# Hybrid decoder layer: recurrence steps of VectorE placed behind later weight units, and the attention projection's wait split

## Chip, cores and metric

One NeuronCore of a Trainium2 chip runs the whole kernel. The metric is the device time of one execution in microseconds, lower is better. Times inside a profile are counted from the first instruction of the profiled execution.

## What is computed

Two layers of a decoder trunk on 256 tokens of width 1024, all in float32. What matters of the reference:

```python
proj = rmsnorm(x, norm1) @ w_in          # [q | k | v | u | g | merge gates], 8704 columns
q, k = apply_rope(q), apply_rope(k)      # 24 heads of 64 each
attn = three dilated windows, softmax over log-sum-exp of the three groups
u_conv = causal conv of width 4 over u
rec = rg_lru(u_conv, ...)                # a = exp(log_a); b = sqrt(-expm1(2 log_a)) * (i * u_conv)
                                         # h[t] = a[t] * h[t-1] + b[t]
lru_out = gelu(g) * rec
mixed = gate0 * (attn @ w_proj_attn) + gate1 * (lru_out @ w_proj_lru)
x = x + mixed @ w_out
x = x + moe_ffn(rmsnorm(x, norm2))       # top-1 of 4 groups, top-2 of 4 experts, 16 experts
```

After the second layer a last rmsnorm follows.

## The kernel before

Every weight comes in units of 128 x 2048 float32 (1 MB). A layer has 44 units for the projections (W_UNITS) and 96 for the experts. A projection unit u lands in one of three raw slots (SyncE's queue, L278), ScalarE rounds it to a high half (`split_w`, L340), VectorE makes the low half as the difference (L642), and TensorE takes three products per tile: high with high, low with high, high with low (L1077 to L1079 where tokens are the rows of the output, L1096 to L1098 where features are). SyncE fetches the next unit into a raw slot once VectorE has made the low half of the unit in it (`low_ready`). ScalarE may overwrite a high slot once TensorE has ended the unit three before (`w_used`).

The order of a layer's units is fixed by GROUP_KINDS: u (units 0 to 3), q (4 to 9), k (10 to 15), v (16 to 21), g (22 to 25), m (26 to 33), pl (34 to 37, projection of the recurrent branch), pa (38 and 39, projection of the attention), wo (40 to 43). Each engine walks through the same list of steps. In the loops of ScalarE and VectorE the split of unit u stands first and then the other work of step p = u - 1, where p counts the units that TensorE has ended. All waits are in program order on each engine, so what stands behind a waiting instruction waits too.

Work that goes beside the units:

- Rotation. At the end of each q or k group (p = 6, 8, 10 and 12, 14, 16) VectorE rotates both token tiles out of PSUM (L798 to L807, a tile at a time). TensorE transposes tile 0 behind the unit of step p + 1 and tile 1 behind that of p + 2 (L1320, it waits for `rot_ready`), and ScalarE copies each to qT or kT (L470). A transpose also waits for the copy before it (`qkT_ready`).
- Recurrence. The gates are made at p = 5 to 8. At p = 9 ScalarE makes decay and tanh (L452, L455), and VectorE the gated input (L812). At p = 11 VectorE squares the decay into s1 (L818) and makes the argument of the square root in s2 (L819, releases `v_ready`). At p = 12 ScalarE takes the square root (L461, waits for `v_ready`, releases `root_ready`). At p = 13 VectorE multiplies (L823) and runs eight scans of 128 x 256 (L825, `rec_ready`). rec is first read at p = 24. The exponentials of the attention, which use s3 again, begin at p = 22.
- Attention. Heads 0 to 7 go beside the units from 22 on. Behind the units of steps 26, 30, 34 and 38 TensorE makes the products of probabilities and values for two heads each (L1337); ScalarE copies the high half (L483) and VectorE the low half (L840, `aT_low`) of that chunk of aT. There are four chunks, and the last is made right before the first pa unit. VectorE's read of the last pl group (L834) stands ahead of its L840.
- The pa units run through `feat_unit` with four k tiles. Before each of the two, TensorE waits for all four chunks:

```python
elif kind == "pa":
    eng.wait_ge(aT_low, l * 4 + 4)
    ins = feat_unit(u % SLOTS, aT_h, aT_l, pair[b], 4)
```

- Behind the first pa unit VectorE reads its result (L897, L900), ScalarE and VectorE make the two halves of mixed (L529, L905, `mix_low`), and the wo units wait for them. Router and experts follow. The expert stage reads its units from a ring of 12, whose fetches wait until TensorE has used the unit before in that place (`unit_used`, and `w_used` for the first ones); the first six are fetched when the last scores and the last products of the attention are done.

Of the kernel before, what the change touches and what calls it, by code (L numbers as in the profile page):

```python
# [44 lines left out]
SLOTS = 3  # L45
# [52 lines left out]
def build(nc, stream, x, small, blockdiag, norm_rows, tables, masks, out):  # L98
# [5 lines left out]
    with ctx:  # L104
# [76 lines left out]
        aT_h, aT_l = (a[:, :].rearrange("p (c n) -> p c n", c=4) for a in (att_h, att_l))  # L181
# [7 lines left out]
        pair = [ctx.enter_context(nc.psum_tensor(f"pair{b}", [P, 1024], f32)) for b in range(2)]  # L189
# [141 lines left out]
        def _(act_eng):  # L331
            eng = act_eng
# [58 lines left out]
            for l in range(LAYERS):  # L391
# [18 lines left out]
                for u in range(3, W_UNITS + 1):  # L410
                    if u < W_UNITS and u - 2 not in PA_STEPS:
                        split_w(l, u)
                    for p in ([u - 1] if u < W_UNITS else [W_UNITS - 1, W_UNITS]):
                        i = GROUP_END.get(p)
                        kind = GROUP_KINDS[i] if i is not None else None
                        b = None if i is None else i % 2
                        done = None if i is None else l * W_UNITS + (p + SLOTS)
                        if kind == "u":
# [6 lines left out]
                            for c in range(4):  # L425
                                ins = nc.scalar.activation(conv[:, c0 + c, :], pair[b][:, c * S:(c + 1) * S],
                                                           ACT.Identity,
                                                           scale=cur[:, C_CW + 24 + c0 + c:C_CW + 25 + c0 + c],
                                                           bias=cur[:, C_CB + c0 + c:C_CB + c0 + c + 1])
# [16 lines left out]
                        if p == 9:  # L446
# [4 lines left out]
                            for c in range(8):  # L451
# [3 lines left out]
                                nc.scalar.activation(rg[:, c, :], rg[:, c, :], ACT.Tanh,  # L455
                                                     scale=sp[:, 7, c:c + 1], bias=sp[:, 7, c:c + 1]
                                                     ).then_inc(t_ready, 1)
                        if p == 12:

                            eng.wait_ge(v_ready, l + 1)  # L460
                            nc.scalar.activation(s2[:, :], s2[:, :], ACT.Sqrt, scale=0.25).then_inc(root_ready, 1)  # L461
# [18 lines left out]
                        if p in PV_STEPS:  # L480
                            c = PV_STEPS[p]
# [13 lines left out]
                        if kind == "m":  # L495
# [4 lines left out]
                            for c in range(4):  # L500
                                cc = 4 * (n % 2) + c
                                bm = C_BM + (8 if n < 2 else 0) + cc
                                ins = nc.scalar.activation(dst[:, cc * S:(cc + 1) * S],
                                                           pair[b][:, c * S:(c + 1) * S], ACT.Tanh, scale=0.5,
                                                           bias=cur[:, bm:bm + 1])
# [123 lines left out]
        def _(dve_eng):  # L629
            eng = dve_eng  # L630
# [75 lines left out]
            for l in range(LAYERS):  # L706
# [54 lines left out]
                for u in range(3, W_UNITS + 1):  # L761
                    if u < W_UNITS and u - 2 not in PA_STEPS:
                        split_w(l, u)
                    for p in ([u - 1] if u < W_UNITS else [W_UNITS - 1, W_UNITS]):
                        i = GROUP_END.get(p)
                        kind = GROUP_KINDS[i] if i is not None else None
                        b = None if i is None else i % 2
                        done = None if i is None else l * W_UNITS + (p + SLOTS)
                        if kind == "u":
# [3 lines left out]
                            for tap in range(2, -1, -1):  # L773
                                for c in range(4 * i, 4 * i + 4):
                                    w = cur[:, C_CW + 8 * tap + c:C_CW + 8 * tap + c + 1]
                                    ins = nc.vector.scalar_tensor_tensor(conv[:, c, :], upad[:, c, tap:tap + S], w,
                                                                         conv[:, c, :], ALU.mult, ALU.add)
# [36 lines left out]
                        if p == 11:  # L814

                            eng.wait_ge(decay_ready, l * 8 + 8)
                            eng.wait_ge(t_ready, l * 8 + 8)
                            chain.link(nc.vector.tensor_tensor(s1[:, :], s0[:, 0:2048], s0[:, 0:2048], ALU.mult))  # L818
                            nc.vector.scalar_tensor_tensor(s2[:, :], s1[:, :], 1.0, s2[:, :], ALU.add, ALU.mult  # L819
                                                           ).then_inc(v_ready, 1)  # L820
                        if p == 13:
                            eng.wait_ge(root_ready, l + 1)
                            chain.link(nc.vector.tensor_tensor(s3[:, :], s3[:, :], s2[:, :], ALU.mult))  # L823
                            for c in range(8):
                                nc.vector.tensor_tensor_scan(rec[:, c * S:(c + 1) * S], decay[:, c, :],  # L825
                                                             s3[:, c * S:(c + 1) * S], 0.0, ALU.mult, ALU.add
                                                             ).then_inc(rec_ready, 1)
# [9 lines left out]
                        if p in PV_STEPS:  # L837
                            c = PV_STEPS[p]
# [220 lines left out]
        def _(pe_eng):  # L1059
            eng = pe_eng  # L1060
# [9 lines left out]
            def tok_unit(slot, xh, xl, outs, k0, start, stop, tile0=None, between={}):  # L1070

                for t in range(len(outs)):
                    for k in range(4):
                        if t == 1 and k in between:
                            between[k]()
                        w = slice(k * 512, (k + 1) * 512)
                        mm(outs[t], xh(k0 + k, t), high[:, slot, w], start=start and k == 0, stop=False)  # L1077
                        mm(outs[t], xh(k0 + k, t), low[:, slot, w], start=False, stop=False)  # L1078
                        ins = mm(outs[t], xl(k0 + k, t), high[:, slot, w], start=False, stop=stop and k == 3)  # L1079
                    if tile0 is not None and t == 0:  # L1080
                        ins.then_inc(tile0, 1)
                return ins

            def feat_unit(slot, xh, xl, out, ktiles, first_of=None, between=None):

                width = UCOL // ktiles
                for f in range(width // P):
                    if f and between is not None:
                        between()
                    o = out[:, f * S:(f + 1) * S]  # L1090
                    for k in range(ktiles):
                        if first_of is not None and f == 0 and k % 2 == 0:

                            eng.wait_ge(hT_low, first_of * 8 + k + 2)
                        w = slice(k * width + f * P, k * width + (f + 1) * P)
                        mm(o, high[:, slot, w], xh[:, k, :], start=k == 0, stop=False)  # L1096
                        mm(o, high[:, slot, w], xl[:, k, :], start=False, stop=False)  # L1097
                        ins = mm(o, low[:, slot, w], xh[:, k, :], start=False, stop=k == ktiles - 1)  # L1098
                return ins
# [125 lines left out]
            for l in range(LAYERS):  # L1225
# [3 lines left out]
                for t in range(NT):  # L1229
                    eng.wait_ge(xn_ready, l * 2 + t + 1)  # L1230
                    for c in range(8):
                        col = (c % 4) * S + t * P
                        ins = nc.tensor.transpose(pair[c // 4][:, col:col + P], xn[:, t, c * P:(c + 1) * P],
                                                  ident[:, :])
                        if t == NT - 1 and c % 2:
                            ins.then_inc(xT_done, 1)
                for i in range(NG):
                    kind, b = GROUP_KINDS[i], i % 2
# [5 lines left out]
                    if 0 <= head < HEADS:  # L1244
# [7 lines left out]
                        for t, g in ((1, 0), (1, 2), (1, 1), (0, 2), (0, 0), (0, 1)):  # L1252
                            c = 4 * g + head // 2
# [3 lines left out]
                            ins = mm(pS[:, col:col + w], qT[hp, c, t * P:(t + 1) * P], kT[hp, c, 0:w],  # L1257
                                     start=True, stop=True)
                        ins.then_inc(qk_done, 1)
                    for n in range(GROUP_UNITS[i]):  # L1260
                        u = GROUP_START[i] + n
# [12 lines left out]
                        if kind in ("u", "g", "m"):  # L1274
                            ins = feat_unit(u % SLOTS, hT_h, hT_l, outs[n], KD, l if u == 0 else None, mid)
                        elif kind in ("q", "k", "v"):
                            ins = tok_unit(u % SLOTS, lambda k, t: hT_h[:, k, t * P:(t + 1) * P],
                                           lambda k, t: hT_l[:, k, t * P:(t + 1) * P], outs, 4 * n, n == 0, last)
                        elif kind == "pl":
                            if n == 0:  # L1280
                                eng.wait_ge(lT_low, l * 2 + 2)
                            ins = feat_unit(u % SLOTS, lT_h, lT_l, outs[n], KD, None, mid)
                        elif kind == "pa":
                            eng.wait_ge(aT_low, l * 4 + 4)
                            ins = feat_unit(u % SLOTS, aT_h, aT_l, pair[b], 4)
                        else:
                            eng.wait_ge(mix_low, l * 2 + n + 1)
                            end = u == W_UNITS - 1
                            ins = tok_unit(u % SLOTS, lambda k, t: hT_h[:, k, t * P:(t + 1) * P],
                                           lambda k, t: hT_l[:, k, t * P:(t + 1) * P], outs, 4 * n, n == 0, last,  # L1290
                                           wo_tile0 if end else None,
                                           {2: lambda: transpose_tile(l, 0), 3: lambda: route_first(l)} if end else {})
                        ins.then_inc(w_used, 1)
                        p = u + 1
# [17 lines left out]
                        for tile in range(NT):  # L1312
                            j = GROUP_END.get(p - 1 - tile)
                            if j is not None and GROUP_KINDS[j] in "qk":
# [4 lines left out]
                                for c in range(4):  # L1319
                                    ins = nc.tensor.transpose(  # L1320
                                        pO[:, c * P:(c + 1) * P],
                                        v[:, 0, 512 + 512 * tile + c * P:512 + 512 * tile + (c + 1) * P],
                                        ident[:, :])
                                ins.then_inc(rotT_done, 1)
                        if p in PV_STEPS:
                            c = PV_STEPS[p]
# [6 lines left out]
                            for kb in range(2):  # L1333
                                for g in range(GROUPS):
                                    for a in range(2):
                                        h = 2 * c + a
                                        ins = mm(pO[a * HD:(a + 1) * HD, kb * P:S],  # L1337
                                                 v[:, kb, g * 512 + h * HD:g * 512 + (h + 1) * HD],
                                                 pT[:, a, (3 * g + 2 * kb) * P:(3 * g + 2 + kb) * P],
                                                 start=kb == 0 and g == 0, stop=kb == 1 and g == GROUPS - 1)  # L1340
# [140 lines left out]
```

## Time and profile before

| | |
|---|---|
| median of three runs | 1138.37 us (1138.28 to 1138.46) |
| the profiled execution | 1136.71 us |
| its span, first to last instruction | 1134.9 us |
| TensorE busy | 1096.0 us, 97% |
| weight loads of TensorE | 787.4 us, 69% |
| VectorE busy | 531.3 us, 47% |
| ScalarE busy | 395.1 us, 35% |
| mean granted clock of TensorE | 0.976 |
| read from memory | 299.33 MB, 265 GB/s over the span |

PE is TensorE's matmuls, PEld its weight loads, DVE is VectorE, ACT ScalarE, POOL GpSimd, SP SyncE. L818 is line 818 of the kernel. In a timeline, the bracket at the end of a row holds how long the engine sat idle before it and what ended that. The granted clock is a share of 2.4 GHz; 0.5 is 1.2 GHz. Matmuls overlap: a matmul's start to the start of the next is less than its duration.

### The profile page before, as it was taken

Reading aid. Unit: us, or ns where it says so; the run is one execution under the profiler, and the core shown is the slowest. Engines: PE = TensorE matmul, PEld = TensorE weight load, DVE = VectorE, ACT = ScalarE, POOL = GpSimd, SP = SyncE. Lnnn points to the kernel's source line nnn. Section 1 sums busy time; section 2 is a strip of 40 time slices with the busy share of each in tenths; the row PEclk is TensorE's granted clock in tenths of the full one; section 3 lists DMA queues with packets and bytes.
Section 4 is the critical chain, followed back from the end, with each engine's and each line's share of the span. In section 5 each row is a group of like instructions: output and inputs, shape, how many; then the busy total and the mean of one; then the engine's idle time right before and its main releaser. Section 6 shows DMA issues by size and latency. Waiting matters only on the chain.

```text
span 1134.9 us, 16066 instructions
## 1 busy us (share of the span) xinstructions
PE 1096.0 (97%) x6506; PEld 787.4 (69%) x6506; DVE 531.3 (47%) x757; ACT 395.1 (35%) x516; POOL 10.6 (1%) x27
## 2 busy tenths in 40 slices
PE   7999899999989999999899989999999999999996
PEld 7987789998874444444498868999988644444443
DVE  5759757856741111111267695586666411111112
ACT  5575346555321111111155743475543111111111
POOL 0000000000000000000000000000000000000000
PEclk8999999999989999999989999999999699999999
DMA  8444443445459999999754345434383699999994
GB/s 331 152 146 148 185 150 148 149 149 234 193 223 361 424 422 421 422 422 422 323 186 169 129 148 195 146 134 144 129 331 131 251 402 422 422 422 422 422 421 164
DMA packets 42677, 301.14 MB, mean 265 GB/s; under 512 B 4736, under 2 KB 5376, under 8 KB 6528
## 3 DMA queue, kind: packets, MB, share of 16 engines
q1 hardware_dynamic: 41184, 296.06, 65.9%
q10 hardware_dynamic: 1440, 4.33, 1.0%
q8 instruction: 38, 0.62, 0.2%
q14 instruction: 15, 0.12, 0.0%
HBM read 299.33 MB, written 1.05 MB: 265 GB/s over the span
## 4 chain that ended last, share of the span: by engine, by line
PE 86%; DVE 7%; ACT 3%; issue 2%; DMA 1%; SPq 0%; POOL 0%; ACTq 0%; POOLq 0%; DVEq 0%
PE pS L1184 30%; PE pair L1096 7%; PE pair L1097 7%; PE pair L1098 7%; PE pair L1077 5%; PE pair L1079 5%; PE pair L1078 5%; PE pS L1119 3%; PE pO L1119 3%; PE pS L1257 2%; PE pair L1108 2%; DVE low L642 2%; PE pair L1109 1%; PE pS L1269 1%; ACT high L340 1%
## 5 line engine op out<-in xcount | busy, mean ns | idle before, releaser
L642 DVE TENSOR_TENSOR low<-raws,high 128x2048 fp32r<-128x2048 f32 x88 | 200.7, 2289 | 123.7 <-ACT high L340 123.7
L340 ACT ACTIVATE high<-raws 128x2048 fp32r<-128x2048 f32 x88 | 168.2, 1915 | 44.0 <-PE pair L1098 24.6
L1184 PE MATMUL pS<-wide,s 128*64 128x512 f32 x768 | 171.0, 594 | 0.0
L1096 PE MATMUL pair<-act_h,high 128*128 128x256 f32 x512 | 148.5, 290 | 5.1 <-DVE act_l L727 5.1
L1097 PE MATMUL pair<-act_l,high 128*128 128x256 f32 x512 | 145.9, 285 | 0.0
L1098 PE MATMUL pair<-act_h,low 128*128 128x256 f32 x512 | 145.8, 285 | 0.0
L1077 PE MATMUL pair<-high,act_h 128*128 128x512 f32 x352 | 142.1, 404 | 0.5 <-DVE act_l L905 0.5
L1079 PE MATMUL pair<-high,act_l 128*128 128x512 f32 x352 | 138.3, 393 | 0.0
L1078 PE MATMUL pair<-low,act_h 128*128 128x512 f32 x352 | 138.1, 392 | 0.0
L1184 PEld LDWEIGHTS pS<-wide,s 128*64 128x64 f32 x768 | 53.7, 137 | 101.7 <-issue 100.5
L1184 PE MATMUL pS<-raws,s 128*64 128x512 f32 x384 | 118.6, 609 | 0.0
L1096 PEld LDWEIGHTS pair<-act_h,high 128*128 128x128 f32 x512 | 99.2, 194 | 7.2 <-DVE low L642 4.6
L1097 PEld LDWEIGHTS pair<-act_l,high 128*128 128x128 f32 x512 | 99.3, 194 | 0.0
L1098 PEld LDWEIGHTS pair<-act_h,low 128*128 128x128 f32 x512 | 99.2, 194 | 0.0
L1184 PEld LDWEIGHTS pS<-raws,s 128*64 128x64 f32 x384 | 35.1, 141 | 70.7 <-issue 70.5
L1079 PEld LDWEIGHTS pair<-high,act_l 128*128 128x128 f32 x352 | 66.7, 189 | 14.6
L1077 PEld LDWEIGHTS pair<-high,act_h 128*128 128x128 f32 x352 | 67.0, 190 | 13.6 <-issue 0.8
L1078 PEld LDWEIGHTS pair<-low,act_h 128*128 128x128 f32 x352 | 66.9, 190 | 12.9
L694 DVE SCALAR_TENSOR_TENSOR lru_l<-pS,ws,lru_h 128x512 fp32r<-128x512 f32 x32 | 24.0, 751 | 101.3 <-ACT lru_h L376 101.3
L675 DVE SCALAR_TENSOR_TENSOR s<-s,pS 128x512 f32<-128x512 f32 x16 | 11.0, 688 | 121.4 <-ACT s L366 121.4
L376 ACT ACTIVATE lru_h<-pS,ws 128x512 fp32r<-128x512 f32 x32 | 22.0, 687 | 119.7 <-PE pS L1184 119.7
L359 ACT ACTIVATE s<-pS 128x512 f32<-128x512 f32 x18 | 10.8, 598 | 146.0 <-PE pS L1119 146.0
(215 smaller groups left out, 1689.2 us busy)
## 6 DMA issues: line engine op xcount, KB each, us to landing
raws<-stream SPq DMA_DIRECT2D x136, 1024.0 KB, 5.3
wide<-stream SPq DMA_DIRECT2D x96, 1024.0 KB, 13.1
v<-stream SPq DMA_DIRECT2D x16, 1024.0 KB, 13.8
at<-stream SPq DMA_DIRECT2D x16, 1024.0 KB, 11.6
s<-stream SPq DMA_DIRECT2D x16, 1024.0 KB, 13.5
at<-blockdiag ACTq DMA_DIRECT2D x2, 1024.0 KB, 5.8
v<-norm_rows ACTq DMA_DIRECT2D x3, 512.0 KB, 5.8
xs<-x_in SPq DMA_DIRECT2D x2, 512.0 KB, 4.7
```

The costliest lines, as they stand in the source:

```text
L340: nc.scalar.activation(high[:, s, :], raws[:, s, :], ACT.Copy).then_inc(high_ready, 1)
L642: nc.vector.tensor_tensor(low[:, s, :], raws[:, s, :], high[:, s, :].bitcast(f32), ALU.subtract).then_inc(low_ready, 1)
L694: nc.vector.scalar_tensor_tensor(y_l[:, cols], bank[1 + half], ws[:, 0:1], y_h[:, cols].bitcast(f32), ALU.mult, ALU.subtract).then_inc([fl ...
L1077: mm(outs[t], xh(k0 + k, t), high[:, slot, w], start=start and k == 0, stop=False)
L1078: mm(outs[t], xh(k0 + k, t), low[:, slot, w], start=False, stop=False)
L1079: ins = mm(outs[t], xl(k0 + k, t), high[:, slot, w], start=False, stop=stop and k == 3)
L1096: mm(o, high[:, slot, w], xh[:, k, :], start=k == 0, stop=False)
L1097: mm(o, high[:, slot, w], xl[:, k, :], start=False, stop=False)
L1098: ins = mm(o, low[:, slot, w], xh[:, k, :], start=False, stop=k == ktiles - 1)
L1108: mm(pair[t][:, cols], pt_01[:, t * P:(t + 1) * P], y_h[:, cols], start=False, stop=False)
L1119: ins = mm(bank[2 + half][:, (c % 4) * P:(c % 4 + 1) * P], part[:, t, c * P:(c + 1) * P], pe_01[:, t, :], start=n == 0, stop=n == 3)
L1184: ins = mm(out[rows, :], x[:, k0 + k, rows], ring[2 * j + a][:, k * 512:(k + 1) * 512], start=start and k == 0, stop=stop and k == 3)
```

## The change

VectorE's L819 moves from step p = 11 to 13, its L823 from 13 to 17, and the eight scans from 13 to 18 (channels 0 to 3) and 19 (4 to 7). ScalarE's square root moves from p = 12 to 14. Before a pa unit TensorE waits for three chunks of aT, and for the fourth within the first feature tile, ahead of the tenth matmul.

```diff
@@ ScalarE
-                        if p == 12:
+                        if p == 14:
 
                             eng.wait_ge(v_ready, l + 1)
                             nc.scalar.activation(s2[:, :], s2[:, :], ACT.Sqrt, scale=0.25).then_inc(root_ready, 1)
@@ VectorE
                             eng.wait_ge(decay_ready, l * 8 + 8)
                             eng.wait_ge(t_ready, l * 8 + 8)
                             chain.link(nc.vector.tensor_tensor(s1[:, :], s0[:, 0:2048], s0[:, 0:2048], ALU.mult))
+                        if p == 13:
                             nc.vector.scalar_tensor_tensor(s2[:, :], s1[:, :], 1.0, s2[:, :], ALU.add, ALU.mult
                                                            ).then_inc(v_ready, 1)
-                        if p == 13:
+                        if p == 17:
                             eng.wait_ge(root_ready, l + 1)
                             chain.link(nc.vector.tensor_tensor(s3[:, :], s3[:, :], s2[:, :], ALU.mult))
-                            for c in range(8):
+                        if p in (18, 19):
+                            for c in range(4 * (p - 18), 4 * (p - 18) + 4):
                                 nc.vector.tensor_tensor_scan(rec[:, c * S:(c + 1) * S], decay[:, c, :],
                                                              s3[:, c * S:(c + 1) * S], 0.0, ALU.mult, ALU.add
                                                              ).then_inc(rec_ready, 1)
@@ TensorE
-            def feat_unit(slot, xh, xl, out, ktiles, first_of=None, between=None):
+            def feat_unit(slot, xh, xl, out, ktiles, first_of=None, between=None, last_low=None):
@@
                             eng.wait_ge(hT_low, first_of * 8 + k + 2)
+                        if last_low is not None and f == 0 and k == ktiles - 1:
+                            eng.wait_ge(aT_low, last_low)
@@
                         elif kind == "pa":
-                            eng.wait_ge(aT_low, l * 4 + 4)
-                            ins = feat_unit(u % SLOTS, aT_h, aT_l, pair[b], 4)
+                            eng.wait_ge(aT_low, l * 4 + 3)
+                            ins = feat_unit(u % SLOTS, aT_h, aT_l, pair[b], 4, None, None, l * 4 + 4)
```

## Rows read from the trace of the kernel before

**Rows 1.** The page: busy us, shares of the chain that ended last, DMA issues.
```profile
PE 1096.0 (97%) x6506; PEld 787.4 (69%) x6506; DVE 531.3 (47%) x757; ACT 395.1 (35%) x516; POOL 10.6 (1%) x27
...
PE 86%; DVE 7%; ACT 3%; issue 2%; DMA 1%; SPq 0%; POOL 0%; ACTq 0%; POOLq 0%; DVEq 0%
...
raws<-stream SPq DMA_DIRECT2D x136, 1024.0 KB, 5.3
```

**Rows 2.** Waits of the whole span: total us, times, longest us.
```profile
PE pO L1320 <- DVE v L807: 8.6, 4, 3.4
...
PE pair L1096 <- DVE att_l L840: 3.9, 2, 1.9
...
ACT high L340 <- DMA raws<-stream: 3.7, 1, 3.7
```

**Rows 3.** Timeline of PE: start us, us, instruction, [idle before, releaser].
```profile
95.13 0.60 PE L1320 MATMUL pO<-ident,v 128*128 128x128 f32 x4
...
102.13 0.66 PE L1320 MATMUL pO<-ident,v 128*128 128x128 f32 x4 [0.93 <-DVE v L807]
...
117.56 1.11 PE L1320 MATMUL pO<-ident,v 128*128 128x128 f32 x4 [3.39 <-DVE v L807]
...
677.13 1.04 PE L1320 MATMUL pO<-ident,v 128*128 128x128 f32 x4 [3.39 <-DVE v L807]
```

**Rows 4.** Windows: us, busy us (count) PE PEld DVE ACT POOL, PEclk, DMA, GB/s.
```profile
95.48:125.45 29.97, 25.65 (x115) 20.70 (x114) 28.30 (x33) 11.41 (x9) 0.00 (x0) 0.94 0.43 161
71.58:77.50 5.92, 5.92 (x32) 4.90 (x30) 5.16 (x7) 5.92 (x11) 0.00 (x0) 1.00 0.29 123
...
117.50:121.00 3.50, 3.44 (x11) 2.91 (x12) 3.40 (x6) 2.29 (x2) 0.00 (x0) 0.52 0.63 262
...
655.03:685.09 30.06, 25.74 (x115) 20.69 (x114) 28.32 (x33) 11.40 (x9) 0.00 (x0) 0.94 0.45 165
```

**Rows 5.** Timeline of DVE, 91 to 116 us.
```profile
91.07 2.29 DVE L642 TENSOR_TENSOR low<-raws,high 128x2048 fp32r<-128x2048 f32 x1
93.27 2.28 DVE L818 TENSOR_TENSOR s<-s 128x2048 f32<-128x2048 f32 x1
95.59 2.29 DVE L819 SCALAR_TENSOR_TENSOR s<-s 128x2048 f32<-128x2048 f32 x1
...
100.00 0.68 DVE L798 TENSOR_TENSOR v<-pair,cos 128x512 f32<-128x512 f32 x1
...
106.25 2.28 DVE L823 TENSOR_TENSOR s<-s 128x2048 f32<-128x2048 f32 x1
108.57 4.76 DVE L825 TENSOR_TENSOR_SCAN s<-s 128x256 f32<-128x256 f32 x8
...
115.44 0.68 DVE L798 TENSOR_TENSOR v<-pair,cos 128x512 f32<-128x512 f32 x1
```

**Rows 6.** Timeline of ACT at the square root.
```profile
97.91 1.92 ACT L461 ACTIVATE s<-s 128x2048 f32<-128x2048 f32 x1 [4.37 <-DVE s L819]
```

**Rows 7.** Timeline of DVE in the v units.
```profile
134.09 2.29 DVE L642 TENSOR_TENSOR low<-raws,high 128x2048 fp32r<-128x2048 f32 x1 [2.45 <-ACT high L340]
140.50 2.29 DVE L642 TENSOR_TENSOR low<-raws,high 128x2048 fp32r<-128x2048 f32 x1 [4.12 <-ACT high L340]
```

**Rows 8.** Timeline of PE at the first pa unit, its first and tenth matmul.
```profile
283.11 0.36 PE L1096 MATMUL pair<-att_h,high 128*128 128x256 f32 x1 [1.93 <-DVE att_l L840]
...
284.25 0.28 PE L1096 MATMUL pair<-att_h,high 128*128 128x256 f32 x1
```

**Rows 9.** Timeline of DVE ahead of it.
```profile
282.55 0.41 DVE L840 TENSOR_TENSOR att_l<-pO,att_h 128x256 fp32r<-128x256 f32 x1
```

**Rows 10.** Windows, in the expert stage; columns as in rows 4.
```profile
400.00:430.00 30.00, 30.00 (x158) 13.31 (x154) 4.38 (x9) 3.44 (x6) 0.00 (x0) 1.00 1.01 422
```

**Rows 11.** Windows, same work in both layers' router stages; columns as in rows 4.
```profile
322.51:341.46 18.95, 16.09 (x78) 12.03 (x78) 8.66 (x44) 2.51 (x7) 0.41 (x1) 0.73 0.63 265
882.20:901.60 19.40, 19.01 (x78) 15.05 (x78) 8.74 (x44) 2.51 (x7) 0.41 (x1) 0.56 0.62 259
```

## The prediction

> **What bounds the kernel now.** The page comes first: TensorE is busy 97% of a span of 1134.9 us, and the chain that ended last runs through it for 86%, but VectorE has 7% of that chain and ScalarE 3% [rows 1]. So the kernel is TensorE's, with places in which another engine leads. The list of waits says which: TensorE's transposes of rotated q and k (L1320) waited 8.6 us for VectorE's L807, in four waits, the longest 3.4; the first matmul of the attention projection waited 3.9 us for L840, in two; the splits of weights (L340, L642) waited on DMA only once in the whole run, at its start [rows 2]. The timeline puts the four: 0.93 us before the transposes at 102.13 and 3.39 us before those at 117.56 (and the same again in the second layer, 559.57 us later: 677.13) [rows 3]. The windows show what it costs: four units with their transposes (12 to 15), from 95.48 to 125.45, took 29.97 us, where an undisturbed one takes 5.92 (71.58 to 77.50). In the 3.5 us after the long wait the granted clock was 0.52, almost wholly at the lower level (1.2 GHz); TensorE had sat idle for 3.39 us before it fell [rows 3, 4].
>
> Why VectorE is late is in its own timeline, which has no idle time from 91.07 on: a split, L818 and L819, a split, the rotation of k1 (100.00 to 104.05), a split, L823, eight scans (108.57 to 113.33), a split, and only then the rotation of k2 at 115.44 [rows 5]. Unit 13, whose end that rotation waits for, had begun right behind the transposes at 102.13 and so had ended near 108.0. The scans stand in its way, and no one needs the scans before step p = 24.
>
> **Recurrence steps.** The same instructions run with the same shapes: 2.28 us for L818, 2.29 for L819, 2.28 for L823, 4.76 for eight scans [rows 5]. Nothing is removed; 2.2 us move from p = 11 to 13 and 7.0 from p = 13 to 17, 18 and 19. I lay VectorE's order out anew with the start-to-start steps of these rows: split 2.2, L818 2.3 with its link, L819 2.2, rotation 4.05 (its first tile is done after 2.07).
> - Split of unit 12 at 91.07, L818 at 93.27, split 13 at 95.6, rotation of k1 at 97.8. Its first tile is done at 99.9. TensorE reaches the transposes at 95.13 + 5.93 = 101.06. Spare: 1.2 us, so the wait of 0.93 goes.
> - Split 14 at 101.85, L819 at 104.05, split 15 at 106.3, rotation of k2 at 108.5 (its unit ends near 107). First tile done at 110.6; TensorE comes at 101.06 + 2 x 5.93 = 112.9. Spare: 2.3 us, so the wait of 3.39 goes, and the half clock behind it.
> - Rotation of k3 follows the end of unit 15 at 118.9 and is done with its first tile at 121.0; TensorE comes at 124.8.
> The stretch becomes 4 x 5.93 = 23.72 us. Gain in the first layer: 29.97 - 23.72 = 6.25 us. Of that the two waits are 0.93 + 3.39 = 4.3, the rest (1.9) is half clock and restart. The second layer's stretch is 30.06 [rows 4], gain 6.35.
>
> What was put later must fit. ScalarE's square root moves to p = 14. It waits for L819, which ends near 106.3, behind its split of unit 15 (done near 104.1) and the load of its table, and ends at 108.3; in the trace it sat 4.37 us in this wait [rows 6]. Behind it in ScalarE's queue stand the copy of k1's second tile, transposed by TensorE at 107.0, and the split of unit 16. TensorE asks for that copy before the transposes at 112.9: 4 us spare. VectorE wants high 16 at 112.5, and it is done near 110.7. From p = 17 on the steps last 5.4 to 5.9 us on TensorE and hold, for VectorE, one split of 2.3 and one of L823 (2.3), four scans (2.4), four scans. That is at most 4.7, and these steps show idle times of 2.45 and 4.12 us before the splits [rows 7]. The two halves of unit u may be made from the end of unit u - 3 on, take 1.9 + 2.3 = 4.2 us, and are read two units (10.9 us) after that: a spare of 6.6 us, so even 2.4 us of delay are not seen. I cost this at nothing; without that cover it would be 7 us a layer. SP's fetches into the three raw slots are released by these splits. In the v units they are asked for up to 2.4 us later than now against the splits around them, and land in some 5.3 us [rows 1], before ScalarE's turn; that there was only one wait on DMA in the run speaks of margin [rows 2]. POOL is not touched. rec is first read at p = 24, some 30 us after p = 19.
>
> **Projection.** TensorE waited 1.93 us before 283.11, and was let go by L840, which ended at 282.96 [rows 8, 9]. Now it waits for three chunks, which are ready since p = 34, and runs k = 0 to 2 of the first feature tile: nine matmuls, 0.20 + 8 x 0.118 = 1.14 us [rows 8]. They fit between the end of the attention products near 281.0 and 283.1. The tenth waits as the first did, until 283.11. The wait shrinks to about 0.8, and the restart after it costs perhaps 0.08 again. Gain: 1.06 to 1.14, I take 1.1 in each layer. L834 and the split before L840 are not moved, so L840 is no earlier. What follows (L897, L900, mix_low) hangs on the end of this unit and moves with it. Bounds: 0 (if the chain behind took it up elsewhere) and 1.14.
>
> **Sum.** 6.25 + 6.35 + 1.1 + 1.1 = 14.8 us. Behind the attention every later stage starts from a TensorE event: the ring's fetches wait for units used, the splits for w_used. The expert stage runs its DMA at a share of 1.01 [rows 10], but its requests come with TensorE's progress, so it moves as a whole. The profiled execution took 1136.71 us (span 1134.9), so 1121.9 for it. The median of the runs is 1138.37, 1.66 us more; the gain is a difference and is taken off it: **1123.6 us**.
>
> **The clock elsewhere.** This is the one thing the sum can't fix. In the router stage the clock was lower in the second layer than in the first: 0.56 against 0.73 over the same stretch of work, and yet the stretch took 19.40 us against 18.95 [rows 11]. So the same instructions met the half clock at different places, at a cost of 0.45 us, since much of it lay in waits. When the whole program moves up by 7 and then 15 us, such stretches may begin and end elsewhere. The bound from rows: a stretch like the one at 117.5 costs 3.5 x (1 - 0.52) = 1.7 us where TensorE has no wait to hide it, either way. The Trainium skill has a rule that speaks to this (TensorE: Matmul & The Clock Gate, Part 1: the HAM clock gate): the window in which activity is judged is free-running and doesn't start with the kernel's own events. By that rule a shift alone can add or remove such a stretch; the row of the two layers agrees that equal work meets different clocks. By the first rows alone the sum is 1123.6; with one stretch more or fewer in each layer it would be 1127.0 or 1120.2.
>
> **Rivals.** By 0.2%, 2.3 us, is meant about what a measurement of this kernel can tell from no change.
> - *The half clock falls otherwise* in the router, the expert entry or the second layer's entry, by one or two such stretches: 1120.2 to 1127.0. For it: rows 11. Against: only 0.45 us came of it there. Chance 0.18.
> - *VectorE is still late in part.* The spare of 1.2 us before k1 and 2.3 us before k2 is worked out from steps; if L819 and the square root delay splits 15 and 16 more than I lay out, a wait of some 2 us a layer stays: 1123.6 + 4 = 1127.6. For it: VectorE has no idle time there. Chance 0.09.
> - *The expert stream takes it back.* DMA is full there [rows 10]; if its start didn't move, the gain of a layer would be lost in its last pair, both layers: about 1138, no change. Against: its fetches wait for TensorE's units. With it goes the case that the change does nothing at L1320, and only the projection's 2.2 us are left (1136.2), which is also within 0.2%. Chance 0.04 together.
> - *Slower: the moved steps make low halves late.* L823 and the scans stand ahead of the splits of units 19 to 21. If the two units of lead were used up, VectorE's 7.0 us would stand whole before those units, with a half clock of 1.7 behind one: 8.7 lost against 7.4 won a layer, so 1138.37 + 2 x 1.3 = 1141. It decides from the point where a split comes over 6.6 us late; the idle times of rows 7 speak against it. Chance 0.03.
>
> **How the numbers follow.** My forecast has 0.66, with a range of its own of 1122 to 1125.5 (from the projection's bounds and half a stretch of clock). With the first two rivals 0.93 ends faster by more than 0.2%, 0.04 within it, 0.03 slower. The range of 1120.5 to 1127.6 takes in the clock's cases and the partial wait, and leaves out under 0.2.
>
> **What would show it.** Right: L807 is gone from TensorE's waits; the stretch of the four k units from unit 12 on takes 23.7 us at clock 1.00; ScalarE's L461 waits about 1 us instead of 4.4; L823 and the scans stand between splits in the v units, with idle time left before each split; the wait before L1096 or its k = 3 is about 0.8 us and twice in all; DVE busy time is the same. Wrong: a wait of L1077 on L642 in the v units, of L1320 on ScalarE's L470, a wait of over 1.5 us in the projection, or a router stage of another length at another clock.

## The result, and the profile after

The changed kernel took 1119.76 us in the median of four executions (1117.81 to 1120.76). The kernel before took 1138.41 beside it (four executions, 1138.28 to 1138.82). The ratio is 0.983, 95% interval 0.982 to 0.985: faster by 18.7 us, where 14.8 was forecast. The profiled execution took 1120.76 us, its span is 1118.9; against the profiled execution of before that is 16.0 us less.

The page of the changed kernel, busy time and the chain that ended last, answers to [rows 1]:

```profile
PE 1089.4 (97%) x6506; PEld 781.9 (70%) x6506; DVE 531.3 (47%) x757; ACT 395.4 (35%) x516; POOL 10.7 (1%) x27
...
PE 94%; DVE 3%; issue 1%; ACT 1%; DMA 1%; SPq 0%; POOL 0%; ACTq 0%; POOLq 0%; DVEq 0%
```

VectorE does the same 757 instructions in the same 531.3 us, but its part of the chain fell from 7% to 3%, and TensorE's rose from 86% to 94%. That is what moving work off the path looks like: none of VectorE's instructions became shorter.

The three largest waits of TensorE's matmuls in the changed kernel and the one for the fourth chunk (total us, times, longest), against [rows 2]:

```profile
PE pair L1100 <- DVE act_l L727: 4.9, 2, 4.2
PE pO L1356 <- DVE sel L993: 4.0, 2, 2.2
PE pair L1112 <- DVE lru_l L694: 3.4, 2, 1.7
...
PE pair L1100 <- DVE att_l L842: 1.2, 2, 0.6
```

The transposes (now L1324) stand nowhere in the list of waits; their 8.6 us are gone. The projection's wait for the fourth chunk (now L842) fell from 3.9 to 1.2 us.

Windows of the units 12 to 15 in both layers, columns as in [rows 4]:

```profile
94.71:118.40 23.69, 23.69 (x115) 19.59 (x114) 21.46 (x24) 12.70 (x10) 0.00 (x0) 1.00 0.57 210
646.49:670.19 23.70, 23.70 (x114) 19.60 (x113) 22.01 (x23) 12.71 (x10) 0.00 (x0) 1.00 0.57 210
```

23.69 us, against 29.97 and 30.06 before, and 23.72 forecast. The clock is 1.00 throughout, TensorE is busy for the whole stretch.

VectorE's timeline from 90 to 136 us, against [rows 5] and [rows 7], and ScalarE's square root, against [rows 6]:

```profile
92.53 2.29 DVE L818 TENSOR_TENSOR s<-s 128x2048 f32<-128x2048 f32 x1
...
97.06 0.69 DVE L798 TENSOR_TENSOR v<-pair,cos 128x512 f32<-128x512 f32 x1
...
103.31 2.28 DVE L820 SCALAR_TENSOR_TENSOR s<-s 128x2048 f32<-128x2048 f32 x1
105.51 2.28 DVE L642 TENSOR_TENSOR low<-raws,high 128x2048 fp32r<-128x2048 f32 x1
107.71 0.68 DVE L798 TENSOR_TENSOR v<-pair,cos 128x512 f32<-128x512 f32 x1
...
124.52 2.29 DVE L824 TENSOR_TENSOR s<-s 128x2048 f32<-128x2048 f32 x1
127.14 2.29 DVE L642 TENSOR_TENSOR low<-raws,high 128x2048 fp32r<-128x2048 f32 x1 [0.34 <-ACT high L340]
129.35 2.43 DVE L827 TENSOR_TENSOR_SCAN s<-s 128x256 f32<-128x256 f32 x4
133.45 2.29 DVE L642 TENSOR_TENSOR low<-raws,high 128x2048 fp32r<-128x2048 f32 x1 [1.68 <-ACT high L340]
```

```profile
105.62 1.92 ACT L461 ACTIVATE s<-s 128x2048 f32<-128x2048 f32 x1 [0.98 <-DVE s L820]
```

This execution began its layer 0.74 us earlier than the other (its L818 starts at 92.53, not 93.27). With that taken off, the layout made ahead holds to 0.1 us: k1's rotation at 97.06 (97.8 forecast), L819 (now L820) at 103.31 (104.05), k2's rotation at 107.71 (108.5). Idle times of 0.34 and 1.68 us are left before two of the splits between the moved steps; the split behind the last four scans (138.04) has none before it, and TensorE waits for none of them. ScalarE waited 0.98 us for its square root, not 4.37.

The matmuls of the first pa unit around its tenth, against [rows 8], and the last matmul of the second pa unit, in the changed kernel and in the kernel before:

```profile
275.15 0.28 PE L1102 MATMUL pair<-att_h,low 128*128 128x256 f32 x1
276.01 0.39 PE L1100 MATMUL pair<-att_h,high 128*128 128x256 f32 x1 [0.58 <-DVE att_l L842]
...
286.43 0.28 PE L1102 MATMUL pair<-att_h,low 128*128 128x256 f32 x1
```

```profile
294.57 0.28 PE L1098 MATMUL pair<-att_h,low 128*128 128x256 f32 x1
```

Nine matmuls run ahead of the chunk, the tenth waits 0.58 us. From the transposes behind unit 15 to this tenth matmul it is 276.01 - 118.06 = 157.95 us, and was 284.25 - 125.10 = 159.15: 1.20 us less; in layer 2 it is 157.95 against 159.17. Not all of that is kept: behind the wait the first matmuls are slower for a moment (0.39 us for the tenth, 0.28 for the others), and this restart now lies behind the tenth matmul and not behind the first. At the last matmul of the second pa unit it is 286.43 - 118.06 = 168.37 us against 294.57 - 125.10 = 169.47: 1.10 us gained, and 1.12 in layer 2.

So the trace has 6.28 + 6.37 + 1.10 + 1.12 = 14.9 us from the two edits. 1.1 us more came from stages that the change doesn't touch, and these went both ways. From the last scatter of the first layer's experts to the first unit of layer 2 it took 15.19 us instead of 14.60. From the router products of L1160 (now L1164) before which TensorE waits 0.78 us, to the first experts' scatter, it took 18.66 and 18.71 instead of 18.95 and 19.35. Up to the transposes at 95.13 us the changed kernel took 94.37.

### The profile page after: what moved, and what is told of

It reads as the page before. It is cut to its first block, busy times and chain, and to the rows that moved or that the text cites. A ratio compares the mean times of both kernels' runs of the same rounds, so it can differ in the third digit from the quotient of the medians.

```text
span 1118.9 us, 16070 instructions
## 1 busy us (share of the span) xinstructions
PE 1089.4 (97%) x6506; PEld 781.9 (70%) x6506; DVE 531.3 (47%) x757; ACT 395.4 (35%) x516; POOL 10.7 (1%) x27
## 4 chain that ended last, share of the span: by engine, by line
PE 94%; DVE 3%; issue 1%; ACT 1%; DMA 1%; SPq 0%; POOL 0%; ACTq 0%; POOLq 0%; DVEq 0%
PE pS L1188 30%; PE pair L1100 7%; PE pair L1079 7%; PE pair L1081 7%; PE pair L1080 7%; PE pair L1101 7%; PE pair L1102 7%; PE pS L1123 3%; PE pO L1123 3%; PE pS L1261 2%; PE pair L1112 2%; PE pair L1113 1%; PE pS L1273 1%; PE pO L1341 1%; PE pO L1324 1%
## 6 DMA issues: line engine op xcount, KB each, us to landing
wide<-stream SPq DMA_DIRECT2D x96, 1024.0 KB, 13.4
at<-stream SPq DMA_DIRECT2D x16, 1024.0 KB, 12.2
```

## Experiments

Theory A: the sum is right, and the rest lies in how the half clock falls, which differs between executions of one kernel. Theory B: the waits at L1320 cost more in most executions than in the trace that was read, so the gain is lasting and larger. Twelve runs were made, three of them of kernels that had run before. Starts of the same landmarks were read from every trace's timeline; the stage times below are differences of such starts.

**The kernel before, again** (no edit).

> The kernel before, once more, with a trace of its own. Theory A (the sum of 14.8 us is right, and the other 3.8 us of the measured 18.6 come from half-clock stretches that fall elsewhere and differ between executions): ratio 1.000, and a trace whose waits at L1320 are again 0.93 and 3.39 us in each layer, while its half-clock stretches outside them may differ from the first trace by one or two of about 3.4 us (0 to 3.4 us of time). Theory B (the waits at L1320 cost more in the timed runs than in the trace, since the half clock behind them lasts longer there): this trace shows more than 3.5 us of half clock behind 117.5 or 677.

1136.56 us in the median of 12 (1133.64 to 1139.39), ratio 0.999 (0.998 to 1.001). The waits at L1320 were 0.94 and 3.36 us in the first layer, then 0.93 and 3.37. The units 12 to 15 took 30.98 us in the first layer and 30.03 in the second. A window over the first layer's long wait and what follows (columns as in [rows 4]):

```profile
113.40:123.40 10.00, 6.67 (x20) 5.50 (x21) 9.60 (x11) 2.40 (x2) 0.00 (x0) 0.66 0.45 138
```

Clock 0.66 over 10 us is 6.8 us at the lower level; in the first trace it was 3.4 us. A part of it lay in the wait, the rest made the stretch 1.0 us longer than the one read ahead of the prediction. So B has a true core, of 1 us in this layer. The spread of 5.8 us, in a kernel that is the same each time, is A's.

**The changed kernel, again.**

> The changed kernel once more. Both theories: ratio 0.981 to 0.987. Theory A: runs spread over some 3 us again (1117.8 to 1120.8), and the trace shows no wait at L1320 and four units of 23.7 us, whatever its total. Theory B: the spread is small and the median is near 1119.8.

1120.93 us in the median of six, 1114.59 to 1121.62: ratio 0.984 (0.982 to 0.987). 23.69 us in both stretches, no wait at L1324. The spread is 7 us, so B's small one is wrong, and A's 3 us were too few. The profiled execution was the fastest seen, 1114.59; most of its lead over the first trace of this kernel lies at the entry of layer 2 (10.45 us from the last scatter to the first unit, not 15.19), which is told below.

**The recurrence steps alone.**

```diff
-                            eng.wait_ge(aT_low, l * 4 + 3)
-                            ins = feat_unit(u % SLOTS, aT_h, aT_l, pair[b], 4, None, None, l * 4 + 4)
+                            eng.wait_ge(aT_low, l * 4 + 4)
+                            ins = feat_unit(u % SLOTS, aT_h, aT_l, pair[b], 4)
```

> Only the recurrence steps are moved; the projection waits for all four chunks as before. Theory A: 12.6 us less than before, plus the clock's share: about 1122 to 1126, with 6.25 and 6.35 us gained at units 12 to 15 in the trace and the wait of 1.93 us before the projection back. Theory B: 16 us less, 1122, as the extra hangs on these waits.

1123.8 us in the median of five, 12.9 less than before beside it; ratio 0.988 (0.985 to 0.991). That is within A's 1122 to 1126, and 3 us short of B's 16. The stretches took 23.69 us. The wait of 1.93 us was back, and with it came what none of the five other traces with this wait showed. First its matmul, then two windows, this kernel's pa units:

```profile
276.87 0.36 PE L1100 MATMUL pair<-att_h,high 128*128 128x256 f32 x1 [1.93 <-DVE att_l L842]
```

```profile
276.90:282.00 5.10, 5.10 (x30) 5.10 (x31) 2.29 (x1) 0.44 (x1) 0.00 (x0) 0.67 0.94 340
276.87:290.35 13.48, 13.23 (x97) 13.06 (x97) 8.23 (x6) 3.60 (x4) 0.00 (x0) 0.87 0.98 381
```

The clock fell behind an idle time of 1.93 us, and the two pa units took 13.48 us; in layer 2 both numbers were the same. The same stretch (283.11 to 295.10) took 11.99 at full clock in the first trace of before. So behind this short wait 1.5 us more can be lost. This execution was the slowest of the five (1126.13); whether the others met it isn't known.

**The projection's wait alone** (the kernel before with only the edits to `feat_unit` and its call).

> Only the projection's wait is split; the recurrence stays at steps 11 and 13. Both theories: 2.2 us less than before in the trace (1.1 a layer). Theory A: the timed runs may move by another one or two half-clock stretches, 1133 to 1138. Theory B: 1136.2, the waits at L1320 stay with all that hangs on them.

1134.61 us in the median of 12 (1128.93 to 1140.21), 2.1 less than before; ratio 0.998 (0.996 to 1.000). The step to the tenth matmul shrank by 1.2 us in both layers, to 157.93, and the step to the last matmul of the pa units by 1.1. The waits at the transposes stayed, with 30.98 and 31.21 us in the stretches. The median lies within A's 1133 to 1138 and 1.6 us under B's 1136.2.

**The eight scans alone** (the kernel before; L819, L823 and the square root stay).

```diff
-                            for c in range(8):
+                        if p in (18, 19):
+                            for c in range(4 * (p - 18), 4 * (p - 18) + 4):
```

> Of the change only the eight scans are moved, from step 13 to 18 and 19; L819 stays at 11, L823 at 13, the square root at 12, and the projection waits as before. By the layout of VectorE's steps in the prediction: the wait of 0.93 us before k1's transposes stays (1.1 us with its step), the wait of 3.39 us before k2's goes with the half clock behind it, as its first tile is then done 4.8 us earlier. Units 12 to 15 take 24.8 us. If the layout is wrong, a part of the second wait stays.

One execution, 1128.31 us. The first transposes of k1, and the window of the units 12 to 15 with their transposes:

```profile
101.78 0.66 PE L1321 MATMUL pO<-ident,v 128*128 128x128 f32 x4 [0.94 <-DVE v L807]
```

```profile
95.13:119.98 24.85, 23.91 (x115) 19.49 (x113) 23.75 (x25) 11.41 (x9) 0.00 (x0) 1.00 0.51 187
```

The first wait stayed at 0.94, the second went with its half clock, 24.85 us against 24.8 expected. The scans are the long wait. The short one went only when L819 moved too, as in the recurrence steps alone; the move of L819 was not run by itself.

**L823 and all scans at step 15** (the changed kernel).

```diff
-                        if p == 17:
+                        if p == 15:
...
-                        if p in (18, 19):
-                            for c in range(4 * (p - 18), 4 * (p - 18) + 4):
+                        if p == 15:
+                            for c in range(8):
```

> The changed kernel with L823 and all eight scans at step 15 instead of 17 to 19. By the layout: VectorE is through them near 121.8 and with split 17 near 124, the rotation of k3 (which needs the end of unit 15 at 118.9) gives its first tile near 126.1, and TensorE comes for it at 124.8: a wait of about 1.3 us before k3's transposes, outside units 12 to 15, which stay at 23.7. If VectorE has more room than laid out, no wait.

One execution, 1128.4 us. VectorE's steps, and the transposes that they make late:

```profile
116.67 4.77 DVE L827 TENSOR_TENSOR_SCAN s<-s 128x256 f32<-128x256 f32 x8
121.35 2.27 DVE L642 TENSOR_TENSOR low<-raws,high 128x2048 fp32r<-128x2048 f32 x1
123.54 0.68 DVE L798 TENSOR_TENSOR v<-pair,cos 128x512 f32<-128x512 f32 x1
```

```profile
125.66 0.55 PE L1324 MATMUL pO<-ident,v 128*128 128x128 f32 x3 [1.13 <-DVE v L807]
```

1.13 us, and 1.10 in layer 2, where 1.3 was expected. The layout by start-to-start steps holds in a case where it forecasts a loss, too. Of the later places tried, only the one behind the last rotation (p = 16) left no wait. The time of this one execution says less than its waits: with their restarts they account for 1.3 us a layer, while the entry of layer 2 and its first units were also slow here (14.22 us from the last scatter to the first unit and 46.54 to the first transposes, against 10.45 and 44.82 in the fastest execution).

**More dummy matmuls where TensorE waits between stages** (both kernels). A dummy matmul is a product of `ones` whose result no one reads, there to keep TensorE busy; the kernel before has 32 at the entry of each layer and 12 ahead of the rank, the products that number the tokens of each expert.

```diff
-WARM_ROUTER = 12
+WARM_ROUTER = 28
...
             def scatter(flow, l, i, halves, stop):
 
+                if stop:
+                    for _ in range(12):
+                        mm(bank[0][:, 0:P], ones[:, :], ones[:, :], start=True, stop=True)
```

> The kernel before with more dummy matmuls of 128 x 128 where TensorE waits between stages: 28 instead of 12 ahead of the rank, and 12 ahead of the last scatter of the experts. Their results are not used. Theory A (the time beyond the sum of 14.8 us lies in half clock at the router and at the second layer's entry, which differ between executions): the half clock in these stages shrinks, and the time falls by 2 to 6 us against before with it. Theory B (the extra hangs on the waits at L1320 themselves): the time falls by no more than 1 to 2 us, and the units 12 to 15 still take 30 to 31.2 us.

> The changed kernel with the same dummy matmuls. Theory A: with the clock kept up in both, this kernel and the one before with the same addition differ by 15 to 17 us in the median, and the spread of either is under 4 us; this one is the fastest, 1112 to 1117. Theory B: they differ by 18 to 19 us again.

1141.28 us on the kernel before (12 executions, ratio 1.003, 1.001 to 1.005) and 1122.06 on the changed one (four, ratio to before 0.987, 0.984 to 0.990). A's forecast of a gain missed: the first got slower, and the second was no faster than the changed kernel without them, so that its 1112 to 1117 and a spread under 4 us (it was 4.9, and 7.6 in the first) missed as well. The half clock came in the router all the same, as this window of the second kernel's router shows, and the added matmuls ahead of the rank ran at it, on the path:

```profile
315.58:335.30 19.72, 19.33 (x83) 17.09 (x85) 8.85 (x44) 2.51 (x7) 0.41 (x1) 0.52 0.61 255
```

From L1160's place to the rank it took 8.4 to 9.5 us, instead of 5.2 to 6.4 in the traces without them. The 12 ahead of the last scatter did their work: scatter to first unit was 10.31 in both. The medians differ by 19.2 us, which favours B, but with four executions of 1121.9 to 1126.7 on one side; the two traces differ by 12.2. By itself this pair decides nothing. One stretch of the first of them says more: in its second layer the long wait didn't bring the clock down.

```profile
677.61 0.66 PE L1323 MATMUL pO<-ident,v 128*128 128x128 f32 x4 [3.36 <-DVE v L807]
```

```profile
677.00:681.00 4.00, 3.39 (x17) 2.91 (x18) 3.90 (x6) 2.41 (x2) 0.00 (x0) 1.00 0.63 250
```

The same idle time, 3.36 us, at clock 1.00: the units 12 to 15 took 28.43 us. So the waits alone cost 28.43 - 23.69 = 4.7 us, and the half clock 1.5 to 2.8 on top in the nine other stretches with these waits (29.97 to 31.24 us). B's 30 to 31.2 held in one layer of this trace and not in the other.

**The dummy matmuls ahead of the last scatter alone**, and the changed kernel a third time.

> The changed kernel a third time, for the size of the gain in many executions. Theory A (15.1 us from the waits and their first stretch of half clock, and what half clock costs before behind the waits beyond that; the rest is how the half clock falls elsewhere): the median lies 15 to 18 us under before. Theory B (a lasting gain of 18 to 19 us): 18 to 19 us under.

> The kernel before with 12 dummy matmuls ahead of the experts' last scatter alone, and 12 ahead of the rank as it was. The step from the last scatter to the first unit of layer 2 takes 10.3 us instead of 13.8 to 14.6; the median falls by 3 to 4 us against before, and the router stages stay as they were.

> The changed kernel with the same 12 dummy matmuls. 10.3 us from the last scatter to the first unit, 23.7 for the units 12 to 15, no wait at L1320: 1114 to 1118, faster than before and than the changed kernel. Theory A: 15 to 17 us under the kernel before with the same addition. Theory B: 18 to 19 us under it.

The changed kernel: 1120.06 us (six, 1116.86 to 1123.59) against 1134.76, so 14.7 less; ratio 0.987 (0.984 to 0.990). That is just under A's 15 to 18, and far from B's. (The 15.1 us named there count the projection's gain up to the tenth matmul; up to the last one they are 14.9.) The kernel before with the addition: 1135.31 (12, 1134.49 to 1136.56), ratio 1.000 (0.999 to 1.001), not the 3 to 4 us hoped for. The entry step fell to 10.31, but in this trace the half clock then met the first units of layer 2 (46.17 us to the first transposes instead of 44.8). The changed kernel with it: 1119.55 (five, 1118.46 to 1119.85), outside the 1114 to 1118 expected and no faster than the changed kernel. What came with the addition is a narrower spread, 2.1 and 1.4 us. In this pair the two orders differ by 1135.31 - 1119.55 = **15.8 us**, within A's 15 to 17.

**Fewer dummy matmuls at the entry of layer 2** (the changed kernel).

```diff
-                keep_warm(WARM)
+                keep_warm(12 if l else WARM)
```

> The changed kernel with 12 instead of 32 dummy matmuls at the entry of layer 2 (layer 1 keeps 32). Theory C (where the half clock falls on that entry, its 32 dummy matmuls of 0.2 us end later than VectorE's normalized tokens and so lie on the path; this is what makes the step from the last scatter to the first unit 15.2 us in one execution and 10.4 in another): at half clock the step takes 11 to 12.5 us instead of 13.4 to 15.2, and at full clock 10.4 as before; the first units may meet the half clock in turn, for up to 1.7 us. Median 1117 to 1119.5. Rival (the dummy matmuls are hidden, the half clock costs through the transposes alone): the step stays at 13.4 to 15.2 us at half clock.

1118.69 us in the median of five (1117.82 to 1119.33), ratio to before 0.984 (0.982 to 0.986). It is the entry that shows the largest swing of the stages read, 10.4 to 15.2 us from the last scatter to the first unit, from one execution to the next. With 12 dummies this step took 10.85 us at half clock, just under the 11 to 12.5 expected and far from the rival's 13.4 to 15.2. Windows from the entry's first dummy matmul to the first unit: the changed kernel's slow case, its fastest execution, and this kernel:

```profile
559.29:570.50 11.21, 10.46 (x48) 10.12 (x49) 5.19 (x9) 4.45 (x9) 2.11 (x5) 0.54 0.29 95
```

```profile
559.07:565.97 6.90, 5.56 (x48) 5.35 (x49) 5.20 (x10) 4.89 (x10) 2.27 (x5) 1.00 0.10 12
```

```profile
561.02:567.89 6.87, 6.16 (x29) 5.79 (x29) 5.20 (x9) 4.45 (x9) 2.11 (x5) 0.51 0.16 21
```

In the first of these, the 32 dummies and the transposes behind them, and VectorE's last normalization of tokens, for which the transposes wait:

```profile
559.29 7.07 PE L1178 MATMUL pS<-ones 128*128 128x128 f32 x32 [1.88 <-issue]
566.15 3.60 PE L1237 MATMUL pair<-ident,s 128*128 128x128 f32 x16
```

```profile
561.74 0.75 DVE L712 TENSOR_SCALAR s<-xs,rstd 128x1024 f32<-128x1024 f32 x1 [0.46 <-POOL rstd L599]
```

48 matmuls (32 dummies and 16 transposes) take 11.21 us at clock 0.54 and 6.90 at 1.00, the latter with 1.3 us idle at the end. With 12 dummies the entry takes 6.87 at clock 0.51. So theory C holds: at the lower clock the transposes start at 566.15, 3.7 us after the tokens are there, because the dummies stand on the path. In the fastest execution they start as the tokens come (562.70 and 562.69). Its first units then ran at half clock (46.23 us instead of 44.8), so that of 4.3 us 2.9 were won in the trace. Whether it is faster than the changed kernel can't be told: 1118.7 in five executions against 1120.6 in 16, from different comparisons.

## Why the prediction was right, and where it failed

- *The waits at the transposes.* Right, in place, cause and size: 6.28 and 6.37 us against 6.25 and 6.35. The scans alone and the scans at step 15 behave as the layout says.
- *What was put later fits.* Right: no wait of the matmuls for a low half, none on ScalarE's copies, 0.98 us at the square root against 1 expected. Not every split kept idle time before it, as was said: the one behind the last four scans has none, at no cost.
- *The projection.* Right: 1.10 and 1.12 us against 1.1, with the restart behind the wait as it was counted. The tenth matmul waited 0.58 us where 0.8 was expected. In a kernel that keeps the old wait behind the new order (the recurrence steps alone) that wait also cost up to 1.5 us of half clock, which the prediction didn't count.
- *The clock elsewhere.* This is the step that failed: the clock's term, put at nothing in the sum and at most at one stretch of 1.7 us in each layer in the range, by the one at 117.5. The measured 1119.76 us lies 3.8 under the forecast and 0.7 under the range's low end of 1120.5, which also left out the prediction's own case of 1120.2. Two things were off. Dummy matmuls and transposes at the entry of layer 2 are on the path at the lower clock, so this stage alone swings by 4.8 us (10.40 to 15.19). And the half clock behind the long wait is not always the 3.4 us of the trace read: in ten such stretches of five traces with the old order the units 12 to 15 took 28.43 to 31.24 us, 30.39 in the mean, so that the change saves 6.7 us a layer in the mean, not 6.3. Both edits together come to 2 x (6.7 + 1.1) = 15.6 us, where the sum had 14.8.
- *The median of before.* This is the other half of the miss. The sum was taken off 1138.4, which four executions agreed on within 0.5 us. In 81 executions over all comparisons the kernel before had a median of 1136.3 and a mean of 1136.4 (1132.7 to 1142.3); the changed kernel in 16 had 1120.6 and 1119.7 (1114.6 to 1123.6). The difference is 15.7 us in the median and 16.7 in the mean. These executions come from several chips; in the two later comparisons in which both kernels ran on one chip the medians differ by 15.8 and 14.7. So of the 18.7 us first measured, some 15 to 17 are the change, and the rest is where the executions of that comparison fell. Why four of them agreed so closely at a value 2 us above the later median was not found; that its chip had a part in it was not tested.
- *The free-running window.* The Trainium skill (TensorE: Matmul & The Clock Gate, Part 1: the HAM clock gate) states that the window in which activity is judged is free-running. The traces agree with it: idle times of 3.36 and 3.37 us at the same place in layer 2 were followed by clock 1.00 in one execution and by half clock in another, and idle times of 1.93 us by full clock in five traces and by a fall in one. By that rule a shift of the program alone could add or remove a half-clock stretch. No run shifted the program and nothing else, so that this is what moved the measured time away from the sum is not shown.
- *The rivals.* VectorE late in part, the expert stream, and low halves late were each ruled out by the trace: the experts took 222.27 to 222.30 us from the first to the last scatter in every trace but one (222.48), before and after. The clock's rival is the nearest to what happened, with a larger price than it was given.

## What to carry to other kernels

Where an engine in step with others has a backlog, lay out its program order anew with start-to-start steps from the trace; that forecast the waits here to some 0.2 us, gained or lost. Here work that no one reads soon had to go behind the last hand-off of the crowded stretch, and not just some steps later. Before a few us are forecast or believed, look at the spread: price the half clock in every stage by what stands on the path there (dummy matmuls too), and take the base from many executions.

## What the runs showed of the hardware

- The same program on the same data spread over 9.6 us (1132.7 to 1142.3 of 1136). The half clock goes with it: the mean granted clock was 0.979 in the shortest execution and 0.967 in the longest. The experts' 222.3 us, at full clock, repeat within 0.2 us.
- An idle time of TensorE of 1.93 us was followed by a fall to half clock twice in one execution, and one of 3.36 us was not followed by one in another. More dummy matmuls were no cure here: 16 more in the router cost some 3 us, as they ran at the lower clock themselves.
- Splitting eight scans 4 and 4 over two steps cost 0.1 us of VectorE's time: 2 x 2.43 us against 4.76.
